# Hybrid decoder layer on eight cores: the first values made while x still arrives, and another order in the gate and query stage

## The chip, the cores and the metric

The kernel runs on one Trainium2 chip, on all eight of its cores. Each core makes 128 of the 1024 tokens; nothing is exchanged between the cores. Core c is given the tokens up to the end of its own block, shifted to the end of a buffer of 1024 with zeros ahead of them, so every core runs the same program. The metric is the device time in microseconds of the slowest core, and a kernel's time is the median of several executions. The engines are TensorE (PE, matmuls), VectorE (DVE), ScalarE (ACT), GpSimd (POOL) and SyncE (SP, which issues most transfers).

## What is computed

One projection of the normalised tokens feeds three groups of heads, whose outputs are gated, joined, projected back, normalised and added to the input:

```python
h = rmsnorm(x, g_pre)
u = h @ w_in          # q_m,k_m,v_m,o_m,z_m (512 each), i_m,f_m (4 each), q_s,k_s,v_s,z_s, q_c,z_c (256 each)
q_m2, k_m2 = split(silu(causal_dwconv(concat(q_m, k_m))))
h_m = mlstm_chunkwise(q_m2, k_m2, v_m, i_m + i_bias, f_m + f_bias)       # 4 heads of 128
y_m = sigmoid(o_m) * head_rmsnorm(h_m) * silu(z_m)
y_s = head_rmsnorm(stick_breaking_attention(q_s, k_s, v_s)) * silu(z_s)   # 4 heads of 64, causal
k_c, v_c = split(rmsnorm(mem, g_mem) @ w_mem_kv)                         # 256 memory tokens
y_c = head_rmsnorm(softmax_attention(q_c, k_c, v_c)) * silu(z_c)         # 4 heads of 64
out = x + rmsnorm(concat(y_m, y_s, y_c) @ w_out, g_post)
```

Each core needs keys and values of all its tokens, but queries and gates of its own 128 alone.

## The kernel before, in words

All matrices are kept as a high and a low part, each rounded to the format that TensorE takes, and a product is the sum of three passes (high by high, low by high, high by low). A **panel** is 256 columns of a weight: 8 k-tiles of 128 rows, 1 MB. ScalarE copies a panel to its high part (`high(name)`, all ScalarE work has line 923), DVE subtracts it to get the low part (`low(name)`, line 1194), and TensorE runs 8 k-tiles times 3 passes over it (`product`, line 494). Panels live in a few homes in SBUF (S0, S1, S2, T, K, H0, H1; the table `HOME`), each fetched when the home's last panel has had its last use. Groups of matmuls share eight PSUM banks (the table `BANK`); a group waits until the one before it in its bank has been copied out (`bank_free`).

Nothing is planned at run time. Each engine has one written list of work, in the order of the code, and the semaphores hold it where something is missing.

*Early stretch.* x comes transposed, in nine pieces on SP's queue (k-tile 0 in two halves of 512 tokens, then one k-tile each), and the 256 columns of the stick-breaking keys (k_s) in four pieces on ScalarE's queue. ScalarE scales each x piece to its high part (`x_high`), DVE makes the low part (`x_low`, line 1183), and TensorE runs the key passes for two halves of the tokens and two halves of the columns in banks 0 to 3 as pieces come. After that come keys and values of the memory (mem_k, mem_v), and then eight tiles of stick-breaking values with the eight columns of the mLSTM gates (v_s0 to v_s7; 128 tokens by 264 columns, 24 matmuls each).

*Norms.* x comes a second time, row by row (xr), and ScalarE and DVE square it for the factors of the norm. The squares are written to banks 4 to 7, which hold nothing then. The factors are turned to a row on TensorE (line 568) and copied by ScalarE (rs_bc), since the keys have their tokens along the row.

*Gate and query stage.* DVE scales the values, scales the keys by rs_bc (line 1252), makes the gates (line 1278 is their running sum, 1232 the low parts of the scaled keys, which SP then moves between partitions, line 397). TensorE makes the own queries (q_s and q_c, the group q_sc), sums the gates (line 574), turns the queries, makes the memory scores (line 664) and, from `key_part(0, 0, 0)` on, the mLSTM keys with the panel k_m0, one third at a time, between these steps. ScalarE's exponentials of the memory scores (pc) end ahead of the first stick-breaking scores (`sb_scores`, lines 619 to 622), one such block for each of four heads. From there on the stick-breaking attention, the mLSTM and the output projection are interleaved on TensorE in the same way.

SP's order in this stage is k_m0, q_s, q_c (after all squares), four moves of keys (each after its low part), q_m0, v_m0. ScalarE has the high copies in the order k_m0, q_s, q_c, row of factors, ..., q_m0, exponentials.

## Time and profile before

| | us |
|---|---|
| three executions | 257.01, 253.68, 257.04 (median 257.01) |
| the profiled execution | 253.87 |
| its slowest core, first to last instruction (span) | 252.2 |
| its fastest core | 246.5 |
| TensorE busy on the slowest core | 238.9 (95%) |
| DVE, ScalarE, GpSimd busy | 157.8, 117.0, 22.8 |

The page and the rows are of core 6, the slowest, unless another core is named. The time of a run stands 1.67 us over the longest span. A matmul counts as busy from its start to its modelled end, so a busy TensorE may still be a slow one; how fast it runs is read from the distance of starts.

### The profile page before, as it was taken

Reading aid. Unit: us, or ns where it says so; the run is one execution under the profiler, and the core shown is the slowest. Engines: PE = TensorE matmul, PEld = TensorE weight load, DVE = VectorE, ACT = ScalarE, POOL = GpSimd, SP = SyncE. Lnnn points to the kernel's source line nnn. Section 1 sums busy time; section 2 is a strip of 40 time slices with the busy share of each in tenths; the row PEclk is TensorE's granted clock in tenths of the full one; section 3 lists DMA queues with packets and bytes.
Section 4 is the critical chain, followed back from the end, with each engine's and each line's share of the span. In section 5 each row is a group of like instructions: output and inputs, shape, how many; then the busy total and the mean of one; then the engine's idle time right before and its main releaser. Section 6 shows DMA issues by size and latency. Waiting matters only on the chain.

```text
span 252.2 us, 3980 instructions; the slowest of 8 cores (246.5 to 252.2 us)
## 1 busy us (share of the span) xinstructions
PE 238.9 (95%) x1635; PEld 217.4 (86%) x1635; DVE 157.8 (63%) x238; ACT 117.0 (46%) x156; POOL 22.8 (9%) x34
## 2 busy tenths in 40 slices
PE   7859999999999979999999999999999999999991
PEld 7638889999999757788699999888988999999890
DVE  0438567647998557375989799149796993224304
ACT  2638488447372192514326266311555757530312
POOL 4000000000000000000000000000000007994000
PEclk9997999999999988999999999999999999999998
DMA  5999999996015810000048040900092777500002
GB/s 118 327 197 355 340 324 342 326 325 196 0 44 125 259 74 3 0 0 3 0 134 368 0 166 3 329 8 0 0 335 29 302 243 261 169 0 1 3 0 83
DMA packets 9377, 36.50 MB, mean 145 GB/s; under 512 B 1040, under 2 KB 3088, under 8 KB 6800
## 3 DMA queue, kind: packets, MB, share of 16 engines
q1 hardware_dynamic: 8640, 35.17, 41.7%
q10 hardware_dynamic: 720, 1.08, 1.9%
q8 instruction: 13, 0.21, 0.3%
q14 instruction: 4, 0.03, 0.0%
HBM read 34.68 MB, written 0.52 MB: 140 GB/s over the span
## 4 chain that ended last, share of the span: by engine, by line
PE 76%; DMA 9%; DVE 9%; issue 2%; ACT 2%; SPq 1%; DVEq 0%
PE ps L494 55%; DMA x_raw<-in_x_t 6%; DMA w_raw<-in_w_in 3%; PE ps L640 3%; PE ps L736 3%; PE ps L887 2%; PE ps L896 2%; DVE ks_low L1232 2%; DVE w_lo L1194 2%; PE ps L651 2%; PE ps L620 1%; PE ps L655 1%; PE ps L632 1%; PE ps L724 1%; PE ps L619 1%
## 5 line engine op out<-in xcount | busy, mean ns | idle before, releaser
L494 PE MATMUL ps<-ht,w_hi 128*128 128x512 f32 x192 | 51.0, 414 | 4.0 <-ACT ht L923 4.0
L494 PEld LDWEIGHTS ps<-ht,w_hi 128*128 128x128 f32 x192 | 36.7, 199 | 12.8 <-ACT ht L923 3.5
L494 PE MATMUL ps<-w_hi,ht 128*128 128x256 f32 x320 | 42.7, 285 | 0.0
L494 PEld LDWEIGHTS ps<-w_hi,ht 128*128 128x128 f32 x320 | 39.9, 191 | 0.2
L923 ACT ACTIVATE w_hi<-w_raw 128x2048 fp32r<-128x2048 f32 (+1 forms) x17 | 27.3, 1608 | 20.7 <-DMA w_raw<-in_w_in 15.1
L1194 DVE TENSOR_TENSOR w_lo<-w_raw,w_hi 128x2048 fp32r<-128x2048 f32 x12 | 27.5, 2289 | 8.1 <-ACT w_hi L923 7.6
L494 PE MATMUL ps<-ht,w_lo 128*128 128x512 f32 x96 | 24.1, 395 | 0.0
L464 POOL TENSOR_TENSOR w_lo<-w_raw,w_hi 128x512 fp32r<-128x512 f32 x4 | 5.0, 1292 | 205.9 <-ACT w_hi L923 205.9
L494 PE MATMUL ps<-w_lo,ht 128*128 128x256 f32 x160 | 22.5, 283 | 0.0
L494 PEld LDWEIGHTS ps<-ht,w_lo 128*128 128x128 f32 x96 | 17.7, 188 | 3.8 <-issue 0.3
L494 PEld LDWEIGHTS ps<-w_lo,ht 128*128 128x128 f32 x160 | 20.6, 192 | 0.0
L1183 DVE SCALAR_TENSOR_TENSOR ht<-x_raw,pt,ht 128x1024 fp32r<-128x1024 f32 (+1 forms) x9 | 10.4, 1164 | 14.9 <-ACT ht L923 14.9
L923 ACT ACTIVATE sb_room<-ps 128x1024 f32<-128x1024 f32 x8 | 8.1, 1026 | 22.2 <-PE ps L622 11.7
L494 PE MATMUL ps<-wvs_hi,ht 128*128 128x264 f32 x128 | 17.1, 286 | 0.0
L494 PEld LDWEIGHTS ps<-wvs_hi,ht 128*128 128x128 f32 x128 | 16.2, 189 | 0.0
L1434 DVE TENSOR_TENSOR kw<-ps,cols 128x512 f32<-128x512 f32 (+1 forms) x8 | 5.0, 624 | 15.6 <-PE ps L724 15.6
L1362 DVE TENSOR_TENSOR_SCAN sb_room<-sb_room 128x1024 f32<-128x1024 f32 x4 | 9.2, 2288 | 6.4 <-ACT sb_room L923 6.4
L923 ACT ACTIVATE v_m<-ps,rsx 128x256 f32<-128x256 f32 x16 | 7.5, 467 | 11.2 <-PE ps L494 11.1
L1347 DVE SCALAR_TENSOR_TENSOR k_m<-k_m,pt 128x1023 f32<-128x1023 f32 (+2 forms) x9 | 11.5, 1282 | 1.5 <-ACT k_m L923 1.3
L923 ACT ACTIVATE ht<-x_raw,pt 128x1024 fp32r<-128x1024 f32 (+1 forms) x9 | 9.4, 1053 | 5.4 <-DMA x_raw<-in_x_t 5.2
L1375 DVE COPY sb_room<-ps 128x512 f32<-128x512 f32 x8 | 5.5, 690 | 7.3 <-PE ps L632 7.3
L464 POOL TENSOR_TENSOR ht<-x_raw,ht 128x512 fp32r<-128x512 f32 x8 | 10.0, 1293 | 0.0
(261 smaller groups left out, 393.0 us busy)
## 6 DMA issues: line engine op xcount, KB each, us to landing
w_raw<-in_w_in SPq DMA_DIRECT2D x10, 1024.0 KB, 7.3
x_raw<-in_x_t SPq DMA_DIRECT2D x7, 512.0 KB, 14.9
w_raw<-in_w_mem_kv SPq DMA_DIRECT2D x2, 1024.0 KB, 22.6
xr<-in_x SPq DMA_DIRECT2D x2, 1024.0 KB, 32.1
xr<-in_x SPq DMA_DIRECT2D x1, 2048.0 KB, 16.6
wk_raw<-in_w_in SPq DMA_DIRECT2D x2, 1024.0 KB, 7.8
wt_raw<-in_w_in SPq DMA_DIRECT2D x2, 1024.0 KB, 6.1
x_raw<-in_w_out SPq DMA_DIRECT2D x2, 1024.0 KB, 6.2
```

Source lines behind the costliest of these rows:

```text
L464: ins = pool.tensor_tensor(lo[:, ks, :], raw[:, ks, :], hi[:, ks, :].bitcast(F32), ALU.subtract)
L494: last = pe.matmul(dst, stat(i, k), move(j, k), start=(n == 0), stop=(n == 3 * KT - 1))
L640: last = pe.matmul(bank(7, DA, DA * h), share_of(h)[:, P * t:P * t + P], v_s[:, t, DA * h:DA * h + DA], start=(t == 0), stop=(t == NT - 1))
L651: pe.matmul(bank(b, 2 * NQ).rearrange("p (i t) -> p i t", i=2), w_part(panel, 0)[:, k, P * a:P * a + P], ht[:, :, k, tok], start=(k == 0), ...
L736: last = pe.matmul(bank(5, VW, VW * i), kw[:, r % 2, 2 * j + i, :], v_m[p][:, t, i, :], start=(t == 0 and i == 0), stop=(t == OWN - 1 and ...
L887: ins = pe.matmul(bank(BANK["out_b"], PW, PW * a), y_part(k, i), w_part(panel, j)[:, k, :], start=(first and k == ks[0] and n == 0 and a = ...
L923: return act.activation(dst, src, f, **kwargs)
L1183: dve.scalar_tensor_tensor(out=ht[:, 1, k, tok], in0=x_raw[:, k, tok], scalar=pt[:, PT_GPRE + k:PT_GPRE + k + 1], in1=ht[:, 0, k, tok].bit ...
L1194: dve.tensor_tensor(w_part(name, 1), w_raw(name), w_part(name, 0).bitcast(F32), ALU.subtract).then_inc(w_lo, 1)
L1347: ins = dve.scalar_tensor_tensor(out=o, in0=src[:, max(first - back, 0):width - back], scalar=w, in1=o, op0=ALU.mult, op1=ALU.add)
L1362: chain(dve.tensor_tensor_scan(keep[:, S - 1::-1], keep[:, S - 1::-1], keep[:, S - 1::-1], 1.0, ALU.mult, ALU.bypass))
L1375: dve.tensor_copy(share_of(h)[:, HALF * part:HALF * part + HALF], bank(6)).then_inc(t_copied, 1)
```

## The change

It makes the values of the first four token tiles (v_s0 to v_s3) together with the keys. They get banks 4 to 7; the squares are therefore written in place, over the rows that they square. Their weights come in four pieces on SP's queue, between the pieces of x, and ScalarE and DVE make high and low parts piece by piece. The key weights, the value weights and x are laid out so that each piece is one block in DRAM. The homes of mem_k and mem_v are exchanged; q_s, q_c and k_m0 are fetched and copied in this order; q_m0 is copied after the exponentials and not before them; the low part of k_m0 is made after that of the queries, and the third and fourth low part of the scaled keys later; and one copy of a turned block goes ahead of a query scaling.

```diff
-HOME = {"k_s": "S0", "mem_k": "S1", "mem_v": "S2", "v_s": "T", "k_m0": "S1", "q_s": "S2", "q_c": "S0", "q_m0": "S2",
+HOME = {"k_s": "S0", "mem_k": "S2", "mem_v": "S1", "v_s": "T", "q_s": "S2", "q_c": "S0", "k_m0": "S1", "q_m0": "S2",
...
-BANK |= {f"v_s{t}": t % 4 for t in range(NT)}
+BANK = {...} | {f"v_s{t}": 4 + t for t in range(NT // 2)}
+BANK |= {"mem_k0": 0, "mem_k1": 1, "mem_v0": 2, "mem_v1": 3} | {f"v_s{t}": t % 4 for t in range(NT // 2, NT)}
...
@@ SP
             for n, (k, tok) in enumerate(X_PARTS):
-                sp.dma_start(x_raw[:, k, tok], x_t[:, k, tok]).then_inc(s_xt[n], 16)
+                sp.dma_start(x_raw[:, k, tok], x_t[k][:, tok]).then_inc(s_xt[n], 16)
+                if n % 2 == 0 and n < KT:
+                    ks = slice(n, n + 2)
+                    sp.dma_start(w_raw("v_s")[:, ks, :], w_vs[n // 2]).then_inc(s_vs[n // 2], 16)
...
-            panel("k_m0")
             panel("q_s")
             sp.wait_ge(sq_act, 5)
             sp.wait_ge(sq_dve, 5)
             panel("q_c")
-            for h in range(H):
+            panel("k_m0")
+            def keys_moved(h):
                 sp.wait_ge(ks_lowed, h + 1)
                 sp.dma_start(...)
+            keys_moved(0)
+            keys_moved(1)
             panel("q_m0")
+            keys_moved(2)
+            keys_moved(3)
             panel("v_m0")
@@ TensorE
+            def early_values(first, end):
+                for t in range(NT // 2):
+                    if first == 0:
+                        open_group(f"v_s{t}")
+                    last = product(bank(BANK[f"v_s{t}"], VSW), lambda i, k: htp[i][:, k, P * t:P * t + P],
+                                   lambda j, k: w_part("v_s", j)[:, k, :], WEIGHTS_MOVE, "v_s", first, end)
+                    if end == 3 * KT:
+                        last.then_inc(pj_done, 1)
...
-                for i, ready in enumerate((hi_done, lo_done)):
-                    for half in range(2):
+                for half in range(2):
+                    for i, ready in enumerate((hi_done, lo_done)):
                         pe.wait_ge(ready, k + 2 if k else half + 1)
                         for a in range(2):
                             keys_of(half, a, 2 * k + i, 2 * k + i + 1)
+                    if half == 0:
+                        if k % 2 == 0:
+                            pe.wait_ge(vs_hi, k // 2 + 1)
+                        early_values(2 * k, 2 * k + 2)
                 if k in (4, 6):
-                    keys_low(k // 2 - 2)
+                    low_passes(k - 4, k - 2)
...
-            for t in range(NT):
+            for t in range(NT // 2, NT):
                 tokens(f"v_s{t}", ("v_s",), t)
                 if t == 5:
                     pe.wait_ge(factors_ready, 1)
+                    for b in range(4, 8):
+                        pe.wait_ge(bank_free[b], 1)
@@ ScalarE
-                chain(func(ps[:, 4 * HALF:6 * HALF], src, ACT.Square, accum_out=ssx[:, t:t + 1]))
+                chain(func(src, src, ACT.Square, accum_out=ssx[:, t:t + 1]))
...
+            high("mem_v")
+            act.wait_ge(s_x[0], 16)
+            squares(xr_45[:, 0, :], 4)
             for half in range(2):
                 for a in range(2):
                     copy_group(f"k_s{half}{a}", ...)
-            high("mem_v")
-            high("v_s")
-            act.wait_ge(s_x[0], 16)
-            squares(xr_45[:, 0, :], 4)
...
@@ DVE, after the low part of the queries
+            low("k_m0")
...
             sb_scan(2)
+            sb_turned(1, 1)
             conv_scale("q", 0)
-            sb_turned(1, 1)
```

What this does to the lists of the engines at the three places that matter:

TensorE at the first piece of x (`ht` is x, `w0` the key weights, `wvs` the value weights). Before:

```order
L494 MATMUL ps<-ht_49,w0_hi_51 128x512 [waits hi_done,ks_hi]
L494 MATMUL ps<-ht_49,w0_hi_51 128x512
L494 MATMUL ps<-ht_49,w0_hi_51 128x512 [waits hi_done]
L494 MATMUL ps<-ht_49,w0_hi_51 128x512
L494 MATMUL ps<-ht_49,w0_hi_51 128x512 [waits lo_done]
L494 MATMUL ps<-ht_49,w0_hi_51 128x512
L494 MATMUL ps<-ht_49,w0_hi_51 128x512 [waits lo_done]
L494 MATMUL ps<-ht_49,w0_hi_51 128x512
```

With the change:

```order
L500 MATMUL ps<-ht_49,w0_hi_51 128x512 [waits hi_done,ks_hi]
L500 MATMUL ps<-ht_49,w0_hi_51 128x512
L500 MATMUL ps<-ht_49,w0_hi_51 128x512 [waits lo_done]
L500 MATMUL ps<-ht_49,w0_hi_51 128x512
L500 MATMUL ps<-wvs_hi_60,ht_49 128x264 [waits vs_hi]
L500 MATMUL ps<-wvs_hi_60,ht_49 128x264 x7
L500 MATMUL ps<-ht_49,w0_hi_51 128x512 [waits hi_done]
L500 MATMUL ps<-ht_49,w0_hi_51 128x512
L500 MATMUL ps<-ht_49,w0_hi_51 128x512 [waits lo_done]
L500 MATMUL ps<-ht_49,w0_hi_51 128x512
```

Both passes of the first half of the tokens, and eight value matmuls, now stand ahead of the second half.

ScalarE from the gates to the exponentials (`w2` is the q_m0 panel before, `w1` the k_m0 panel with the change, `pc` the exponentials). Before:

```order
L923 ACTIVATE k_stack_71<-k_s_78 64x1024 [waits ks_scaled] x4
L923 ACTIVATE fabs_120<-fabs_120 128x32 [waits fabs_ready,consts_ready]
L923 ACTIVATE fabs_120<-fabs_120,onec_136 128x32 [waits self_act]
L923 ACTIVATE q_twice_113<-ps,rsx_138 128x4x64 [waits pj_done]
L923 ACTIVATE q_twice_113<-ps,rsx_138 128x4x64
L923 ACTIVATE sq_126<-ps,rsx_138 128x256
L923 ACTIVATE q_hi_98<-ps 128x512 [waits qt_ready,qt_done]
L923 ACTIVATE q_c_115<-ps 128x256
L923 ACTIVATE w2_hi_57<-w2_raw_59 128x2048 [waits s_raw_S2]
L923 ACTIVATE pc_91,sums_142<-ps,nmx_141 128x256 [waits mx_ready]
```

With the change:

```order
L943 ACTIVATE k_stack_71<-k_s_78 64x1024 [waits ks_scaled] x4
L943 ACTIVATE w1_hi_54<-w1_raw_56 128x2048 [waits s_raw_S1]
L943 ACTIVATE fabs_120<-fabs_120 128x32 [waits fabs_ready,consts_ready]
L943 ACTIVATE fabs_120<-fabs_120,onec_136 128x32 [waits self_act]
L943 ACTIVATE q_twice_113<-ps,rsx_138 128x4x64 [waits pj_done]
L943 ACTIVATE q_twice_113<-ps,rsx_138 128x4x64
L943 ACTIVATE sq_126<-ps,rsx_138 128x256
L943 ACTIVATE q_hi_98<-ps 128x512 [waits qt_ready,qt_done]
L943 ACTIVATE q_c_115<-ps 128x256
L943 ACTIVATE pc_91,sums_142<-ps,nmx_141 128x256 [waits mx_ready]
```

No panel copy stands between the turned queries and the exponentials any more; that of k_m0 now stands ahead of the gates.

DVE around the scaling of the keys (`w1` k_m0, `w2` q_s, `w0` q_c; `gt` and `v_s` are the two halves of one value tile's scaling). Before:

```order
L1194 TENSOR_TENSOR w1_lo_55<-w1_raw_56,w1_hi_54 128x2048 [waits self_dve,w_hi]
L1238 TENSOR_SCALAR gt_118<-ps,rsx_138 128x8 [waits pj_done]
L1239 TENSOR_SCALAR v_s_90<-ps,rsx_138 128x256
L1194 TENSOR_TENSOR w2_lo_58<-w2_raw_59,w2_hi_57 128x2048 [waits self_dve,w_hi]
L1238 TENSOR_SCALAR gt_118<-ps,rsx_138 128x8 [waits pj_done]
L1239 TENSOR_SCALAR v_s_90<-ps,rsx_138 128x256
L1194 TENSOR_TENSOR w0_lo_52<-w0_raw_53,w0_hi_51 128x2048 [waits self_dve,w_hi]
L1252 TENSOR_TENSOR k_s_78<-k_s_78,rs_bc_95 128x1024 [waits ks_copied,bc_ready]
L1252 TENSOR_TENSOR k_s_78<-k_s_78,rs_bc_95 128x1024
```

With the change:

```order
L1221 TENSOR_TENSOR w2_lo_58<-w2_raw_59,w2_hi_57 128x2048 [waits self_dve,w_hi]
L1266 TENSOR_SCALAR gt_118<-ps,rsx_138 128x8 [waits pj_done]
L1267 TENSOR_SCALAR v_s_90<-ps,rsx_138 128x256
L1277 TENSOR_TENSOR k_s_78<-k_s_78,rs_bc_95 128x1024 [waits self_dve,ks_copied,bc_ready]
L1277 TENSOR_TENSOR k_s_78<-k_s_78,rs_bc_95 128x1024
L1266 TENSOR_SCALAR gt_118<-ps,rsx_138 128x8 [waits pj_done]
L1267 TENSOR_SCALAR v_s_90<-ps,rsx_138 128x256
L1221 TENSOR_TENSOR w0_lo_52<-w0_raw_53,w0_hi_51 128x2048 [waits self_dve,w_hi]
```

The keys are scaled after one low pass and not after three; the q_c pass and one value tile now follow them, ahead of the gates.

## Rows read from the trace of the kernel before

**Rows 1.** The page, first line: the slowest core's span, and the range over the cores.
```profile
span 252.2 us, 3980 instructions; the slowest of 8 cores (246.5 to 252.2 us)
```

**Rows 2.** Waits of TensorE, core 6: waiting line, releaser, total, times, longest.
```profile
PE ps L494 <- ACT ht L923: 4.0, 2, 2.8
...
PE ps L619 <- ACT pc L923: 1.3, 1, 1.3
PE ps L640 <- DVE sb_room L1375: 0.6, 1, 0.6
```

**Rows 3.** Timeline, core 6, key stretch: start, length, instruction, idle before and releaser.
```profile
9.68 6.16 PE L494 MATMUL ps<-ht,w_hi 128*128 128x512 f32 x24 [1.11 <-ACT ht L923]
...
17.48 1.15 ACT L923 ACTIVATE ht<-x_raw,pt 128x1024 fp32r<-128x1024 f32 x1 [4.20 <-DMA x_raw<-in_x_t]
...
32.85 3.79 PE L494 MATMUL ps<-ht,w_lo 128*128 128x512 f32 x16
...
36.47 2.08 PE L494 MATMUL ps<-mt,w_hi 128*128 128x256 f32 x16
```

**Rows 4.** Windows, core 6: length, busy per engine, granted clock, DMA share, GB/s.
```profile
4.00:8.00 4.00, 4.00 (x36) 4.00 (x36) 0.00 (x0) 1.28 (x1) 0.00 (x0) 1.00 0.81 158
...
9.68:36.47 26.79, 23.95 (x96) 18.70 (x97) 18.06 (x22) 16.95 (x23) 0.00 (x0) 0.94 0.98 313
...
12.00:16.00 4.00, 3.83 (x16) 2.40 (x14) 2.56 (x3) 1.15 (x1) 0.00 (x0) 1.00 0.92 167
...
36.00:40.00 4.00, 4.00 (x33) 3.90 (x32) 0.67 (x1) 3.57 (x4) 0.00 (x0) 1.00 1.00 340
...
92.00:96.00 4.00, 4.00 (x13) 2.89 (x14) 0.96 (x1) 3.97 (x7) 0.00 (x0) 0.65 0.00 0
```

**Rows 5.** Timeline, core 6, TensorE at two value tiles and the turned factors.
```profile
47.98 2.12 PE L494 MATMUL ps<-wvs_hi,ht 128*128 128x264 f32 x16
...
50.91 2.12 PE L494 MATMUL ps<-wvs_hi,ht 128*128 128x264 f32 x16
...
65.54 1.25 PE L568 MATMUL ps<-ident,rsx 128*128 128x128 f32 x10
```

**Rows 6.** Timeline, core 6, gate and query stage.
```profile
80.11 0.30 PE L574 MATMUL ps<-lf,tri 128*128 128x28 f32 x2
...
86.24 0.17 DVE L1309 TENSOR_SCALAR nmx<-mx 128x4 f32<-128x4 f32 x1
...
87.66 1.92 ACT L923 ACTIVATE w_hi<-w_raw 128x2048 fp32r<-128x2048 f32 x1 [5.19 <-DMA w_raw<-in_w_in]
...
91.45 0.49 PE L619 MATMUL ps<-k_stack,q_hi 128*128 128x512 f32 x1 [1.31 <-ACT pc L923]
...
100.74 0.40 PE L619 MATMUL ps<-k_stack,q_hi 128*128 128x512 f32 x1
```

**Rows 7.** Timeline, core 4 (the fastest), TensorE: gate sums, first and second scores.
```profile
77.57 0.30 PE L574 MATMUL ps<-lf,tri 128*128 128x28 f32 x2
...
87.44 0.40 PE L619 MATMUL ps<-k_stack,q_hi 128*128 128x512 f32 x1
...
95.03 0.40 PE L619 MATMUL ps<-k_stack,q_hi 128*128 128x512 f32 x1
```

**Rows 8.** Timeline, core 6, ScalarE and DVE from the last squares to the gates.
```profile
53.25 1.03 ACT L923 ACTIVATE ps<-xr 128x1024 f32<-128x1024 f32 x1 [4.07 <-DMA xr<-in_x]
...
59.89 0.23 DVE L1238 TENSOR_SCALAR gt<-ps,rsx 128x8 f32<-128x8 f32 x1 [0.91 <-PE ps L494]
...
60.66 2.29 DVE L1194 TENSOR_TENSOR w_lo<-w_raw,w_hi 128x2048 fp32r<-128x2048 f32 x1
...
62.23 1.92 ACT L923 ACTIVATE w_hi<-w_raw 128x2048 fp32r<-128x2048 f32 x1 [1.04 <-DMA w_raw<-in_w_in]
...
68.80 2.35 DVE L1252 TENSOR_TENSOR k_s<-k_s,rs_bc 128x1024 f32<-128x1024 f32 x2
...
76.56 0.41 DVE L1278 TENSOR_TENSOR_SCAN cols<-ones,lf 128x7 f32<-128x7 f32 x4
```

88 lines of the change are left out of this document (47 added, 41 removed).

## The prediction

> **What bounds the kernel now.** I read the cores first: eight spans from 246.5 to 252.2 us [rows 1], and the slowest sets the time. The waits of TensorE name, apart from its start, three places where it stands still on that core, core 6: 4.0 us for the x of the keys, 1.3 us for the exponentials of the memory attention, 0.6 us for a copied block of the stick-breaking weights [rows 2]. Elsewhere it runs in order without a gap, so what the change is worth is read at these places.
>
> The timeline shows the first one. The keys run from 9.68 to 36.47 [rows 3]. At full clock sixteen such matmuls take 3.62 us (32.85 to 36.47), 0.226 each, so the 96 need 21.7 us of the 26.8; the other 5.1 are waits and a lower clock. ScalarE there stood 4.20 us before 17.48, waiting for a piece of x [rows 3]. The windows say why: this core received 158 GB/s from 4 to 8 us and 167 from 12 to 16, against 340 later [rows 4].
>
> The second place is the query stage. On core 6 TensorE goes from the gate sums (80.11) to the first scores (91.45) in 11.34 us and from there to the second (100.74) in 9.29 [rows 6]. Core 4, which does not wait there, takes 9.87 and 7.59 [rows 7]. On core 6 ScalarE's weight copy at 87.66 had waited 5.19 us for a panel [rows 6], and the exponentials stood queued behind it; after the wait the granted clock was 0.65 in 92 to 96 [rows 4]. From the second scores to the end both cores take 151.4 us (252.2 - 100.74; 246.5 - 95.03), so what is won ahead of the second scores stays won unless a new wait arises.
>
> **Early values.** Four of the eight value tiles leave the stretch behind the memory projections and run between the key passes, on banks 4 to 7. A tile costs 2.93 us (47.98 to 50.91 [rows 5]): 11.7 us for four, 0.122 a matmul. Early work becomes 21.7 + 11.7 = 33.4 us; the first piece of x adds some 0.3, since its first value pass stands behind a DVE pass. From 9.68 this ends at 43.4 if nothing is late. The two engines that feed it had 18.06 (DVE) and 16.95 us (ScalarE) of work in those 26.79 [rows 4]; the four added passes on each, even at the 2.29 us of a whole panel's low pass [rows 8], make 27.2 and 26.1, under 33.4. That is the cover; it fails only if x comes late.
>
> x does come later: 1.08 MB of value weights (128 x 2112 x 4 bytes) now stand among its pieces on SP's queue. Ahead of the third and fourth pieces stand 0.54 MB of them, 3.2 us at 167 GB/s or 1.6 at 340 [rows 4]; TensorE needs a piece 1 us later than before for each piece ahead (eight value matmuls), so up to 2.5 us of waiting are possible. Against that stand the contiguous blocks. No row shows their price: at the lower bound they change nothing, at the other end the early stretch runs at 340 GB/s, and then the 0.63 MB of 4 to 8 us (158 GB/s for 4 us) take 1.9 us and the start moves 2.1 us forward. The early end is thus between 41.4 and 46; I take 44.0, nearest to the row of the start as it is. Before, the same work was done at 36.47 + 11.7 = 48.2. Gain **4.2 us**.
>
> ScalarE now copies the key groups behind a square and a weight copy, and the memory projections need the first key bank. A square is 1.03 us [rows 8]; between 0 and 2 us, and I take 0, because the last key group ends 2 us (16 value matmuls) ahead of the early end. Squares written in place cost what they cost now, within 0.1 us.
>
> **From the early end to the gate sums.** From 36.47 to the turned factors at 65.54 lie 29.07 us [rows 3, 5]; without the four tiles 17.35. From there to the gate sums at 80.11 [rows 6] lie 14.57. TensorE is ready at 44.0 + 17.35 + 14.57 = 75.9. The sums need the gates from DVE, and here the change puts a wait: ScalarE copies the q_c weights ahead of the row of factors. That panel is fetched when all squares are done, and its copy began at 62.23 after a wait for the transfer [rows 8]. The bytes ahead of it are the same in sum, so I keep 62.23. Then 1.92 for its copy and 1.03 for the row of factors (a pass over 128x1024 with one end in PSUM, as the square at 53.25) give 65.2. From the scaled keys to the end of the gate scans DVE took 8.17 us (68.80 to 76.97), and now holds in between also the scaling of one value tile (0.77, from 59.89 to the low pass at 60.66) and one low pass (2.29) [rows 8]: 65.2 + 8.17 + 3.06 = 76.5, 76.6 with the hand-over. TensorE waits **0.7 us**. An earlier early end would not help here; earlier transfers would.
>
> **Query stage.** The q_m0 copy leaves its place ahead of the exponentials, and its panel is fetched after two of the four moved keys, so the 1.47 us (11.34 - 9.87) and the slow clock's 1.70 (9.29 - 7.59) should go: **-3.2 us**. In exchange DVE does the k_m0 low pass (2.29) right behind the low part of the queries, and the third part of that key group needs it: between 0 and 2.29 us. The pass starts about when TensorE starts the second part, whose eight matmuls (1.8 us) cover most of it: I take **+0.55 us**. The maxima queue behind it on DVE. Those of the memory scores were ready at 86.41 [rows 6], 6.3 us after the gate sums; 2.29 later at most is 8.6, and the exponentials take 1.87 (89.58 to 91.45), together 10.5 against TensorE's 9.87 + 0.55 = 10.4: no wait worth counting. Two low parts of keys move behind the maxima; their heads are scored only after the second scores. The k_m0 panel is now fetched behind q_c's: one panel of 1.05 MB at 340 GB/s after 62.23 is 65.3, when ScalarE has the row of factors and four key stacks still ahead of its copy. The turned block that TensorE waits 0.6 us for [rows 2] is now copied ahead of a query scaling: **-0.6**.
>
> **Sum.** -4.2 + 0.7 - 3.2 + 0.55 - 0.6 = -6.7, so 252.2 becomes 245.5. The profiled execution was 253.87 us, 1.67 over its span: **247.2 us**. That execution lies at the low end of the times shown (253.68 to 257.04, median 257.01); I take the number as it is, because the spread of the cores comes from the early stretch, which gets slack.
>
> **Rivals.**
> *The transfers run at 340 GB/s from the start.* The early end is 41.4 (-6.8 in place of -4.2), the q_c panel comes 4 us earlier and the gate wait goes: 247.2 - 2.6 - 0.7 = 243.9. For it: the slow windows are just those of the strided first pieces. Against it: pieces strided in the same way came at 313 GB/s in the mean of the key stretch [rows 4]. The Trainium skill, HBM Reference, Specifications, gives each of two cores on one stack about 358 GB/s; by it the start would move 2.2 us and this case end at 243.8. The 340 of this core agrees with that figure, and its 158 shows that something else than the share holds the early stretch. Chance 0.17.
>
> *The fill starves.* The added weights hold x up by as much as the values fill, the early end stays at 48.2, and only the query stage gains (its gate wait then vanishes): 247.2 + 4.2 - 0.7 = 250.7. For it: the 167 GB/s stretch lies at the pieces that get 0.54 MB put ahead. Against it: behind the last piece 8.4 us of work remain (one piece 2.8, low passes 5.6), which catches up. The Trainium skill, DMA: Bandwidth & Descriptors, Rules for kernel authors, asks for 1 MiB or more a transfer for full bandwidth; by it the four quarter-size transfers of the change cost rate, and the time would be this rival's 250.7. The row of 9.68 to 36.47 does not bear it out: x comes in it in half-size pieces, at 313 GB/s together with what follows. Chance 0.12.
>
> *A new wait at the gate sums.* If the q_c panel lands 2 us later, TensorE waits 2.7 us in place of 0.7, and as after the wait at 91.45 the clock falls, which cost 1.70: 247.2 + 2.0 + 1.7 = 250.9. For it: ScalarE's order holds the factors behind that transfer. Against it: same bytes ahead. Chance 0.11.
>
> *Slower.* Eight cores reading dense blocks collide, and the 6.3 MB of the early stretch (4.2 of x, 2.1 of the two weights) come at 167 GB/s in place of 313 [rows 4]: 37.8 in place of 20.2 us. All that queues behind, the q_c panel too, is 17.6 us later; the gate sums are at 94.1 in place of 80.11, less the 3.2 of the later stages: 252.2 + 10.8 + 1.7 = 264.7. It decides against the change once the gates pass 83.3, a delay of 6.8 us, that is below 234 GB/s in the mean. No row holds such a rate for long. Chance 0.05.
>
> The forecast keeps 0.55, with 245.5 to 249.5 as its own range. All but the slow case and the edges of the others lie in **243.2 to 251.5**. A measurement of this kernel tells about 2% from no change. All cases but the last lie over 2% under 257.01, but the lowest time shown is 253.68, against which 250.7 and 250.9 are under 2%; half of those two cases and a little of the forecast's upper end count as no change: faster 0.78, same 0.17, slower 0.05.
>
> **What would show it.** In the timeline, memory projections starting at 44 (41.4 or 48 for the rivals), with 192 key and value matmuls ahead of them and no wait above 1.5 us; the gate sums at 76 to 77 with a wait for DVE under 1 us; first scores some 10.4 us behind, the second 7.6 behind those, without a wait for the exponentials; a granted clock of 1.0 from 16 to 24 us and in the query stage; and 151 us from the second scores to the end. The cores' spans should lie closer together. It is wrong if the 4 to 16 us windows fall under 230 GB/s, or if TensorE waits over 2 us at the gate sums.

## The result, and the profile after

The changed kernel takes **250.63 us** in the median of six executions (250.25 to 251.23); six of the kernel before, the first three among them, give 254.84 (253.68 to 257.04). The ratio is **0.984, with a 95% interval of 0.980 to 0.988**: 1.6% faster, inside the 2% named above as no change. The forecast was 247.2; the time lies at the upper end of the range, where the rivals "the fill starves" (250.7) and "a new wait" (250.9) stood. Executions with a die at a lower clock, or far above the fastest, are left out of the medians and means below, but in the set of the first four experiments, where the second die ran lower every time, the spans of the first die's four cores are compared and not the times.

First line of the page of the changed kernel, which answers to [rows 1]:

```profile
span 249.3 us, 3982 instructions; the slowest of 8 cores (244.8 to 249.3 us)
```

The waits of TensorE on that core, core 0 (columns as in [rows 2]):

```profile
PE ps L535 <- POOL ident L445: 1.6, 1, 1.6
PE ps L594 <- DVE cols L1305: 1.3, 1, 1.3
PE ps L500 <- ACT ht L943: 1.1, 1, 1.1
PE ps L500 <- DVE ht L1210: 1.0, 2, 0.5
```

Two waits of [rows 2] are gone, the 1.3 us for the exponentials and the 0.6 us for the turned block. The wait for x has fallen from 4.0 to 2.1 us (L943 and L1210 together). A new one stands at the gate sums, L594. Its timeline on TensorE answers to [rows 3, 5, 6]:

```profile
10.45 1.50 PE L500 MATMUL ps<-ht,w_hi 128*128 128x512 f32 x4 [1.07 <-ACT ht L943]
...
46.21 1.00 PE L500 MATMUL ps<-mt,w_hi 128*128 128x256 f32 x7
...
63.57 1.25 PE L588 MATMUL ps<-ident,rsx 128*128 128x128 f32 x10
...
79.64 0.41 PE L594 MATMUL ps<-lf,tri 128*128 128x28 f32 x2 [1.34 <-DVE cols L1305]
...
80.94 3.49 PE L500 MATMUL ps<-ht,w_hi 128*128 128x512 f32 x8
...
91.15 0.40 PE L639 MATMUL ps<-k_stack,q_hi 128*128 128x512 f32 x1
...
98.74 0.40 PE L639 MATMUL ps<-k_stack,q_hi 128*128 128x512 f32 x1
```

The early end, where the memory projections start, is 46.21 in place of the forecast 44.0. From there to the turned factors are 17.36 us (17.35 forecast), from the gate sums to the first scores 11.51 (10.42 forecast), to the second 7.59 (7.59), to the end 150.6. The windows of this core (columns as in [rows 4]) show the rate and the clock:

```profile
4.00:8.00 4.00, 4.00 (x29) 4.00 (x29) 0.00 (x0) 0.74 (x1) 0.00 (x0) 1.00 0.82 239
12.00:16.00 4.00, 3.57 (x22) 2.90 (x21) 1.52 (x2) 1.71 (x3) 0.00 (x0) 1.00 1.00 306
44.00:48.00 4.00, 4.00 (x33) 3.92 (x33) 1.24 (x2) 0.75 (x2) 0.00 (x0) 1.00 0.18 41
80.00:84.00 4.00, 4.00 (x19) 3.30 (x19) 3.53 (x9) 0.87 (x2) 0.00 (x0) 0.66 0.78 280
84.00:88.00 4.00, 4.00 (x21) 2.41 (x20) 3.73 (x9) 0.35 (x1) 0.00 (x0) 0.92 0.00 0
```

The windows at 158 and 167 GB/s of [rows 4] are gone on this core: 239 and 306 here. They are not gone on every core: core 5 still had 162 GB/s from 4 to 8 us, which is under the 230 that the prediction named as a sign of being wrong. But the transfers nearly stop in 44 to 48 us (41 GB/s), where they ran at 337 on core 6 before. And behind the wait at 79.64 the granted clock is 0.66 and 0.92 (a part of each window at 1.2 and not 2.4 GHz), so that eight matmuls take 3.49 us in place of 2.0.

What makes the gates late is on ScalarE, DVE and SP of the same core (rows answering to [rows 8]):

```profile
44.46 0.37 SPq L388 DMA_DIRECT2D xr<-in_x  x1
...
57.69 0.33 SPq L371 DMA_DIRECT2D w_raw<-in_w_in  x1
...
54.41 1.23 DVE L1203 SCALAR_TENSOR_TENSOR xr<-xr 128x1024 f32<-128x1024 f32 x1 [8.14 <-DMA xr<-in_x]
...
56.47 1.06 ACT L943 ACTIVATE xr<-xr 128x1024 f32<-128x1024 f32 x1
...
65.58 1.92 ACT L943 ACTIVATE w_hi<-w_raw 128x2048 fp32r<-128x2048 f32 x1 [4.57 <-DMA w_raw<-in_w_in]
67.40 1.00 ACT L943 ACTIVATE rs_bc<-ps 128x1024 f32<-128x1024 f32 x1
```

SP issued the same two transfers earlier on core 6 of the kernel before, the squares' x and the q_c panel:

```profile
36.67 0.37 SPq L386 DMA_DIRECT2D xr<-in_x  x1
...
56.12 0.33 SPq L372 DMA_DIRECT2D w_raw<-in_w_in  x1
```

The last part of x for the squares goes into the slot of the key weights, so SP issues it only when the last key group is done: at 44.46, against 36.67 before, and by then the queue has run dry. It lands at 54.41 (53.25 before), the squares end at 57.6, the q_c panel is fetched behind them (57.69) and its copy begins at 65.58 in place of 62.23, and the row of factors waits behind it in ScalarE's order.

The other cores differ mostly in the early end, 43.98 to 48.34. Core 5, the last, had stood 3.54 us for one piece of x, and ran at a clock of 0.57 around it (ScalarE's timeline and a window of that core):

```profile
18.11 1.15 ACT L943 ACTIVATE ht<-x_raw,pt 128x1024 fp32r<-128x1024 f32 x1 [3.54 <-DMA x_raw<-in_x_t]
16.00:20.00 4.00, 3.91 (x15) 2.90 (x13) 0.71 (x1) 1.89 (x3) 0.00 (x0) 0.57 0.96 327
```

### The profile page after: what moved, and what is told of

Its sections match the earlier page's. It is cut to its first block, busy times and chain, and to the rows that moved or that the text cites. A ratio compares the mean times of both kernels' runs of the same rounds, so it can differ in the third digit from the quotient of the medians.

```text
span 249.3 us, 3982 instructions; the slowest of 8 cores (244.8 to 249.3 us)
## 1 busy us (share of the span) xinstructions
PE 238.5 (96%) x1635; PEld 216.9 (87%) x1635; DVE 157.4 (63%) x241; ACT 117.0 (47%) x159; POOL 22.8 (9%) x34
## 4 chain that ended last, share of the span: by engine, by line
PE 79%; DMA 8%; DVE 5%; ACT 4%; issue 1%; SPq 1%; DVEq 0%; ACTq 0%
PE ps L500 57%; DMA x_raw<-in_x_t 5%; DMA w_raw<-in_w_in 3%; PE ps L660 3%; PE ps L756 3%; PE ps L907 2%; PE ps L916 2%; PE ps L671 2%; PE ps L652 1%; ACT xr L943 1%; PE ps L640 1%; PE ps L675 1%; PE ps L744 1%; PE ps L639 1%; DVE ks_low L1260 1%
## 5 line engine op out<-in xcount | busy, mean ns | idle before, releaser
L500 PEld LDWEIGHTS ps<-ht,w_hi 128*128 128x128 f32 x192 | 35.0, 193 | 10.0 <-DVE ht L1210 2.3
L943 ACT ACTIVATE w_hi<-w_raw 128x2048 fp32r<-128x2048 f32 (+1 forms) x17 | 27.3, 1607 | 17.8 <-DMA w_raw<-in_w_in 9.4
L1210 DVE SCALAR_TENSOR_TENSOR ht<-x_raw,pt,ht 128x1024 fp32r<-128x1024 f32 (+1 forms) x9 | 10.5, 1164 | 15.8 <-ACT ht L943 15.8
L500 PE MATMUL ps<-wvs_hi,ht 128*128 128x264 f32 x128 | 17.7, 286 | 0.0
L500 PEld LDWEIGHTS ps<-wvs_hi,ht 128*128 128x128 f32 x128 | 17.0, 189 | 0.7
L943 ACT ACTIVATE sb_room<-ps 128x1024 f32<-128x1024 f32 x8 | 8.1, 1026 | 18.4 <-PE ps L652 10.5
L943 ACT ACTIVATE v_m<-ps,rsx 128x256 f32<-128x256 f32 x16 | 7.5, 466 | 10.9 <-PE ps L500 10.8
L943 ACT ACTIVATE ht<-x_raw,pt 128x1024 fp32r<-128x1024 f32 (+1 forms) x9 | 9.5, 1050 | 5.0 <-DMA x_raw<-in_x_t 5.0
L1203 DVE SCALAR_TENSOR_TENSOR xr<-xr 128x1024 f32<-128x1024 f32 x4 | 4.9, 1221 | 8.6 <-DMA xr<-in_x 8.5
```

Of the source, the lines that this page charges most:

```text
L500: last = pe.matmul(dst, stat(i, k), move(j, k), start=(n == 0), stop=(n == 3 * KT - 1))
L943: return act.activation(dst, src, f, **kwargs)
L1210: dve.scalar_tensor_tensor(out=ht[:, 1, k, tok], in0=x_raw[:, k, tok], scalar=pt[:, PT_GPRE + k:PT_GPRE + k + 1], in1=ht[:, 0, k, tok].bit ...
```

## The experiments

**What is compared.** Each set of kernels ran on one chip with the kernel before beside it, so from set to set only what is measured against the kernel before is compared. The table holds means over the cores of the profiled execution (the first die's four cores in the rows marked with a star, eight in the others). "Early end" is the start of the memory projections; 11.7 us are added in brackets where the four value tiles come later. "Lost" is the time from the first key matmul to there, less 21.7 us of key matmuls (and 11.7 of values where they are early). The changed kernel stands twice, from two sets: its early end differs by 0.7 us between them, so differences of that size are not read.

| kernel | first key matmul | early end | lost | wait at gates, longest |
|---|---|---|---|---|
| before | 9.68 | 35.57 (47.3) | 4.2 | none |
| after | 9.80 | 46.10 | 2.9 | 1.34 |
| after, beside its variants | 10.51 | 46.76 | 2.9 | 1.02 |
| after, strided * | 11.32 | 49.92 | 5.2 | 0.29 |
| before, q_m0 moved * | 9.98 | 35.52 (47.2) | 3.8 | none |
| before, dense * | 9.35 | 33.28 (45.0) | 2.2 | none |
| before, dense, q_m0 moved | 9.25 | 33.11 (44.8) | 2.2 | none |
| after, q_c behind * | 9.43 | 46.03 | 3.2 | none |
| after, keys in turn | 10.19 | 44.88 | 1.3 | 0.78 |
| after, low passes early | 9.80 | 45.11 | 1.9 | 1.36 |
| after, these three | 9.96 | 44.53 | 1.2 | none |
| these three, longer warm-up | 12.06 | 45.94 | 0.5 | none |
| best, no early values | 9.38 | 32.19 (43.9) | 1.1 | none |

Two theories stood against each other. One: the early values fill TensorE's waits, as the prediction has it, and only the late q_c panel spoils the gain. The other: the dense layout makes the early gain, and the values fill nothing, because their weights hold x back. The runs speak for the second.

### The dense layout alone, and the change without it

The change with the layout undone (x_t, w_ks and w_vs are stored as before):

```diff
-sp.dma_start(x_raw[:, k, tok], x_t[k][:, tok])
+sp.dma_start(x_raw[:, k, tok], x_t[:, k, tok])
-sp.dma_start(w_raw("v_s")[:, ks, :], w_vs[n // 2])
+sp.dma_start(w_raw("v_s")[:, ks, :], w_vs[:, ks, :])
-act.dma_start(w_raw("k_s")[:, ks, :], w_ks[n])
+act.dma_start(w_raw("k_s")[:, ks, :], w_ks[:, ks, :])
```

> The kernel after, with the pieces of x and of the two weights read as strided parts of larger arrays again, as before. Theory (the dense layout is what lifted the slow windows of the first 16 us): the windows of 4 to 8 and 12 to 16 us fall back towards 160 GB/s on most cores, TensorE waits 2 to 3 us more for x, the memory projections start at 47 to 50 in place of 44 to 48.3, and the time is 252.5 to 254. Rival (the layout does nothing; the slow windows before were chance or start-up): 250 to 251.5 with the windows as after. A third reading, that the value weights in the queue starve the keys whatever the layout, would show as windows at 310 GB/s with waits as after.

And the kernel before with the layout alone (x and key weights; the values stay late):

```diff
-sp.dma_start(x_raw[:, k, tok], x_t[:, k, tok])
+sp.dma_start(x_raw[:, k, tok], x_t[k][:, tok])
-act.dma_start(w_raw("k_s")[:, ks, :], w_in[IN_PANELS.index("k_s")][:, ks, :])
+act.dma_start(w_raw("k_s")[:, ks, :], w_ks[n])
```

> The kernel before, with the dense layout of x and of the key weights alone. Theory: its slow windows go, the early end falls by 2 to 3 us on the cores that waited, but a later panel still ends the wait of the query stage on some cores, so the time falls by less: 252 to 254 against 254.84. Rival (layout does nothing): 254 to 255.5. Second rival (the transfers, not TensorE, carry the query stage's panel, and come earlier as a whole): 251 to 252, with the wait for the exponentials gone as well.

The window of 4 to 8 us on core 1, the change strided and then the kernel before dense, each with the start of the memory projections:

```profile
4.00:8.00 4.00, 4.00 (x25) 4.00 (x25) 0.00 (x0) 1.28 (x1) 0.00 (x0) 1.00 0.88 125
48.79 1.48 PE L500 MATMUL ps<-mt,w_hi 128*128 128x256 f32 x11
```

```profile
4.00:8.00 4.00, 4.00 (x30) 4.00 (x30) 0.00 (x0) 1.18 (x2) 0.00 (x0) 1.00 0.99 287
33.50 2.08 PE L494 MATMUL ps<-mt,w_hi 128*128 128x256 f32 x16
```

On the first die's cores the change strided got 253, 125, 190 and 171 GB/s in that window, the kernel before dense 261, 287, 258 and 240. The kernel before strided (the run with the moved q_m0 panel, of the same set) got 132, 207, 268 and 120. The mean span of these cores was 251.66 for the kernel before (7 executions), 251.24 for the change without the layout (9) and **249.03** for the layout alone (6). So the layout is worth some 2.6 us by itself; the 0.4 of the rest of the change without it is no more than the spread of these means (0.2 and 0.4). The kernel before stands at 249.8 to 250.3 on these cores in the other sets, so only differences within this set count. Read with the table: early values lose 5.2 us strided where the kernel before loses 4.2 and 3.8 (one core of the four lost 10.2, the others 2.2 to 4.5), and 2.9 dense where the layout alone loses 2.2. In neither is a gain from the filling to be seen. The layout did not remove the wait for the q_m0 panel: core 2 of the kernel before, dense, stood 1.85 us ahead of its first scores.

```profile
90.16 0.62 PE L619 MATMUL ps<-k_stack,q_hi 128*128 128x512 f32 x1 [1.85 <-ACT pc L923]
```

### The q_m0 panel moved, alone

The kernel before with this one part of the query stage (the low pass and the transfer move in the same way, behind the first key scaling and two moved keys):

```diff
             func(q_c[:, :, :]..., bank(4, PW), ACT.Copy).then_inc(q_ready, 1)
-            high("q_m0")
             act.wait_ge(mx_ready, 1)
...
             turned_shares(0)
+            high("q_m0")
             sb_keep(1)
```

> The kernel before, with only the q_m0 panel's copy, low pass and transfer moved behind the exponentials, as the change does. Forecast of the prediction: up to 3.2 us on a core that waited there (first scores 11.34 and second 9.29 become 9.9 and 7.6), none on a core that did not; the slowest core is one that waited, so the time is 251.5 to 253. Rival (the wait only moves, to the gates or to a later copy): 254 to 255.5, with an interval over 1.00.

TensorE on core 0, gate sums, first and second scores:

```profile
81.73 0.30 PE L578 MATMUL ps<-lf,tri 128*128 128x28 f32 x2
...
91.60 0.40 PE L623 MATMUL ps<-k_stack,q_hi 128*128 128x512 f32 x1
...
99.19 0.40 PE L623 MATMUL ps<-k_stack,q_hi 128*128 128x512 f32 x1
```

9.87 and 7.59, and so on every one of the eight cores (9.85 to 9.88, 7.58 to 7.61): the wait for the exponentials is gone and did not come back elsewhere. The first die's mean span falls by 0.7 us (251.66 to 250.93, 5 executions), which is within its spread, its slowest core by 3.1 in the mean (255.43 to 252.30): it is a gain of the late cores, as expected.

### The q_c copy behind the row of factors

```diff
             high("q_s")
-            high("q_c")
             act.wait_ge(bc_done, 1)
             func(rs_bc[:, :], ps[:, 4 * HALF:6 * HALF], ACT.Copy).then_inc(bc_ready, 1)
             func(rm_bc[:, :], bank(6, NM), ACT.Copy).then_inc(bc_ready, 1)
+            high("q_c")
```

> The kernel after, with ScalarE's copy of the q_c weights put behind the copies of the row of factors. Theory (the gate sums are late because ScalarE stands in order behind the q_c transfer): the factors' copy starts at once behind the turned factors, 1 to 2.5 us earlier; DVE's gate scans end 2 us or more ahead of TensorE, the wait for them (1.34 us on the slowest core, 0.6 on another) and the lower clock behind it (1.1) vanish, and each core takes 10.4 us from the gate sums to the first scores. The time falls by the excess of the slowest core only, since other cores are held by a late early end: 249 to 250.3 against 250.6. Rival (the q_c copy, now some 1 us later, becomes the wait, at the last product of the queries): a new wait of TensorE of 0.5 to 1.5 us there and a time of 250.5 to 251.5.

ScalarE, DVE and TensorE on core 0:

```profile
64.15 1.25 PE L588 MATMUL ps<-ident,rsx 128*128 128x128 f32 x10
65.44 1.03 ACT L943 ACTIVATE rs_bc<-ps 128x1024 f32<-128x1024 f32 x1 [4.37 <-PE ps L588]
...
77.25 0.41 DVE L1305 TENSOR_TENSOR_SCAN cols<-ones,lf 128x7 f32<-128x7 f32 x4
...
78.72 0.30 PE L594 MATMUL ps<-lf,tri 128*128 128x28 f32 x2
...
89.14 0.40 PE L639 MATMUL ps<-k_stack,q_hi 128*128 128x512 f32 x1
```

The factors' copy now starts on TensorE's word (1.29 us behind the turned factors in place of 3.83), the scans end 1.1 us ahead of the gate sums, and gate sums to first scores is 10.42. All four cores take 14.57 to 14.58 us from the turned factors to the gate sums. So it was ScalarE's order behind the q_c transfer that held the gates. The slack is smaller than the 2 us expected. The first die's mean span is 247.93 (6 executions), 3.7 below the kernel before in this set, where the layout alone is 2.6 below it.

### Weights in turn, low passes early, and both

The key weights come on SP's queue, each piece ahead of the x that needs it:

```diff
                 if n % 2 == 0 and n < KT:
                     ks = slice(n, n + 2)
+                    if n:
+                        sp.dma_start(w_raw("k_s")[:, ks, :], w_ks[n // 2]).then_inc(s_ks[n // 2], 16)
...
-            for n in range(KT // 2):
-                ks = slice(2 * n, 2 * n + 2)
-                act.dma_start(w_raw("k_s")[:, ks, :], w_ks[n]).then_inc(s_ks[n], 16)
+            act.dma_start(w_raw("k_s")[:, 0:2, :], w_ks[0]).then_inc(s_ks[0], 16)
```

> The kernel after, with the second to fourth piece of the key weights (0.75 MB) issued on SP's queue, each ahead of the first x piece that needs it, in place of all at the start on ScalarE's queue. Theory (the early stretch is late because x pieces come late behind weights that are not yet needed): the second and third feature tile of x land 1 to 2 us earlier, TensorE's waits for x fall by as much, the mean early end goes from 46.1 to 44.5 to 45.5, and the time is 249 to 250. Rival (the pieces only change places, since all are needed in the end and the rate is the same): the last x piece lands as before, the early end and the time stay: 250.2 to 251. Second rival (one queue carries less than two): a later last piece and 251 to 252.

Each pair's low passes stand right behind it (the same on DVE):

```diff
-                if k in (4, 6):
-                    low_passes(k - 4, k - 2)
-            low_passes(4, KT)
+                if k % 2:
+                    low_passes(k - 1, k + 1)
```

> The kernel after, with the low passes of each pair of feature tiles (2.8 us of TensorE work) right behind that pair in place of two pairs later, on DVE as well. Theory (TensorE had too little ready work while x was late, and 5.6 us too much behind the last piece): the waits at the third to sixth piece are filled, the clock stays at 1.0 in 8 to 24 us, the mean early end goes from 46.1 to 43.5 to 44.5; the wait for the gates stays or grows to 1 to 2.5 us on the cores with the earliest end, so the time is 248.5 to 249.5. Rival (DVE's low passes now come just before they are needed and TensorE waits for DVE in place of x): early end 46 to 47, time 250.5 to 252.

Both, with the q_c copy behind the factors:

> The kernel after, with three edits: the key weights in turn, the low passes right behind their pair, and the q_c copy behind the factors' copies. Theory: an early end of 43.3 to 44.5 on every core (9.6 + 33.7 of matmuls), 17.4 us to the turned factors, 14.6 to the gate sums without a wait, 10.4 and 7.6 to the second scores, 150.7 to the end: 244 to 245.5 of span, 246 to 247.5 of time. Rival (an earlier early end is given back at the gates, since the squares' x copy and the q_c panel do not come earlier): a wait for the gates of 1 to 2 us again, 248 to 249.5.

And the changed kernel beside them:

> The kernel after, unchanged, beside its variants on the same chip. Every theory: the ratio to the kernel before as measured, 0.984, within its interval of 0.980 to 0.988.

| kernel | time, us | mean span, us | ratio to before, 95% interval |
|---|---|---|---|
| before | 254.68 | 249.8 | |
| after | 250.05 | 247.0 | 0.986 (0.979 to 0.993) |
| keys in turn | 249.46 | 245.9 | 0.981 (0.976 to 0.986) |
| low passes early | 249.62 | 246.2 | 0.982 (0.976 to 0.987) |
| all three | 249.26 | 245.2 | 0.981 (0.976 to 0.987) |

The intervals overlap, so the times do not tell the variants apart; the mean spans (of all cores and executions) do, by 0.9 to 1.8 us from the changed kernel. Each of the two single edits shortens the lost time (1.3 and 1.9 in place of 2.9), as its theory has it. With the keys in turn ScalarE copies the fourth piece of x at 14.23 us in the mean of the cores in place of 15.85, so x was late behind weights that were not yet needed. That the low passes help says that TensorE had too little ready work; their early end, 45.1, misses the 43.5 to 44.5 expected. The waits at the gates stay in both; TensorE of the second on core 3:

```profile
79.07 0.41 PE L593 MATMUL ps<-lf,tri 128*128 128x28 f32 x2 [1.36 <-DVE cols L1304]
```

All three together have the lowest mean early end and no gate wait on any core, and still miss their 246 to 247.5; the time is that of the rival, but not by its wait. TensorE's first key matmul on core 0, and its window:

```profile
10.44 1.68 PE L502 MATMUL ps<-ht,w_hi 128*128 128x512 f32 x4 [1.71 <-ACT ht L944]
12.00:16.00 4.00, 4.00 (x17) 3.53 (x16) 3.27 (x5) 2.72 (x5) 0.00 (x0) 0.62 0.98 320
```

Core 0 idled for 1.71 us between the warm-up and the first x, its clock was 0.62 in 12 to 16, and it took 35.8 us to its early end; core 5, after 2.01 us idle and with a clock of 0.65, took 35.7; core 4 started at 8.79 without that idle time and took 34.2. On these slowest cores the rest of the loss lies in the first piece.

### A longer warm-up

```diff
-WARM_UP = 24
+WARM_UP = 36
```

> The kernel with all three edits of the run before, and 36 warm-up matmuls on TensorE in place of 24 (0.13 us each, so about 1.6 us longer). Theory (what still holds the slowest cores is the first piece: it came at 10.4 to 10.6 us on cores whose TensorE had then stood still for 1.7 to 2.0 us, and they ran at a granted clock of 0.62 in 12 to 16 us, which cost 1.6 us more than the cores that started at 8.8 to 9.6): no idle time above 0.5 us ahead of the first key matmul, a clock of 1.0 from 8 to 20 us on all cores, 34.2 us from the first key matmul to the memory projections everywhere, an early end of at most 44.9; the cores that could start early lose up to 1.5 us and have the slack for it. Time 247.3 to 248.5. Rival (the late start alone counts, the clock does not): 249 to 249.5 as the run before; it would also be so if the longer warm-up only delays every core.

TensorE on core 0, and the warm-up of the kernel without this edit, on core 4:

```profile
1.59 10.59 PE L537 MATMUL ps<-ident 128*128 128x128 f32 x72 [1.59 <-POOL ident L447]
11.94 1.19 PE L502 MATMUL ps<-ht,w_hi 128*128 128x512 f32 x4
```

```profile
1.59 7.34 PE L537 MATMUL ps<-ident 128*128 128x128 f32 x48 [1.59 <-POOL ident L447]
```

249.13 us, ratio 0.977 (0.968 to 0.986): a miss, and the time of the rival, that the longer warm-up only delays every core. The length was misread. Each of these float32 products is two matmuls in the trace (48 for 24), so 12 more cost about 3.2 us and not 1.6, and every core started at 11.2 to 12.6. The clock part of the theory held: from the first key matmul to the early end all cores now take 33.82 to 33.90 us, where they took 34.2 to 35.8. So the slow clock had cost the late cores some 1.6 us (35.8 against 34.2 without the edit), and the later start took away what its absence gave.

### The values late again

The kernel before with the layout and the moved q_m0 panel, that is the two edits shown above together and nothing else of the change:

> The kernel before, with the dense layout and the moved q_m0 panel together, so the change without the early values (and without the moved k_m0 panel and squares). Theory of the prediction (the early values fill TensorE's waits and are worth some 3 us beyond the layout): 252.5 to 253.5. Rival that the runs so far point to (the values fill waits that the dense layout has mostly removed, and their weights hold x back by as much): 250 to 251, equal to the kernel after within 0.5 us. Third (the early values cost time): 248.5 to 249.5.

**248.88 us, ratio 0.978 (0.968 to 0.987)**, so the third reading. Its page begins:

```profile
span 246.3 us, 3980 instructions; the slowest of 8 cores (245.0 to 246.3 us)
```

The mean span of its four executions is 246.0 us, against 247.1 and 247.0 in the two sets of the changed kernel (6 and 3 executions); that is 3.9 below the kernel before of its set, where the changed kernel is 2.7 below that of its own. It has no gate wait, its memory projections start at 32.45 to 33.68, and its first scores come 9.87 us behind the gate sums. The intervals of the two ratios overlap, so the times show only that the early values, with the orders that came with them, gain nothing; that the whole costs about 1 us is what the mean spans point to. How much of it is the values' own stays open, for the changed kernel with the q_c copy behind, which has no gate wait either, is 3.7 below the kernel before of its set. By stage, in the means of the profiled executions (1.5 us apart), the changed kernel has its early end 1.3 us later (46.10 against 44.8), the gate sums 0.3, the first scores 0.7 (the k_m0 low pass and the clock behind the gate wait), and gains 0.8 behind the second scores (the turned block).

ScalarE's copy of the fourth x piece (k-tile 2) shows what holds the early end. On core 0, in the changed kernel and then without early values:

```profile
15.96 1.15 ACT L943 ACTIVATE ht<-x_raw,pt 128x1024 fp32r<-128x1024 f32 x1 [2.11 <-DMA x_raw<-in_x_t]
```

```profile
12.90 1.15 ACT L927 ACTIVATE ht<-x_raw,pt 128x1024 fp32r<-128x1024 f32 x1 [1.05 <-DMA x_raw<-in_x_t]
```

In the mean of the cores it starts at 15.85 and at 12.28, and in the changed kernel it waits for the transfer on all eight. So the piece comes 3.6 us later where the value weights stand in the queue, and only sixteen value matmuls (2.0 us) stand ahead of it to fill that time.

The kernel with the three edits and the longer warm-up, with the values made late again:

```diff
             panel("mem_v")
+            for n in range(KT // 2):
+                sp.dma_start(w_raw("v_s")[:, 2 * n:2 * n + 2, :], w_vs[n]).then_inc(s_vs[n], 16)
...
-                early_values(LOW + n, LOW + end)
...
-            for t in range(NT // 2, NT):
+            for t in range(NT):
                 tokens(f"v_s{t}", ("v_s",), t)
```

> The kernel with all three edits and the longer warm-up, but with the values of the first 512 tokens made behind the memory projections again and their weights fetched behind those of the memory values; all other orders as in it. Theory (with x no longer held back, TensorE needs the values as filling, since key matmuls alone are done faster than x arrives): memory projections at 32.5 to 34.5, that is 44.2 to 46.2 when 11.7 us of values are added, 0 to 1.5 us worse than the early values; time 248 to 250. Rival (the value weights among the x pieces cost what the filling gives): the same within 0.4 us, 247.3 to 248.5.

257.22 us, ratio 1.009 (1.006 to 1.013): no answer to its question, since another wait took it. ScalarE and TensorE on core 0:

```profile
31.75 1.97 PE L503 MATMUL ps<-ht,w_lo 128*128 128x512 f32 x8
37.68 1.06 ACT L941 ACTIVATE xr<-xr 128x1024 f32<-128x1024 f32 x1 [2.52 <-DMA xr<-in_x]
38.95 2.04 ACT L941 ACTIVATE k_s<-ps 128x512 f32<-128x512 f32 x3
39.69 1.62 PE L503 MATMUL ps<-mt,w_hi 128*128 128x256 f32 x6 [5.97 <-issue]
```

The memory projections take the bank of the first key group, and the change had put the copy of that group behind a square on ScalarE, which here waits for its x until 37.68. The prediction had taken 0 for this order out of a bound of 0 to 2 us; with the values early it is 0, with the values late it is 5.5 to 6.1 on the eight cores. The keys themselves ran from 11.71 to 33.7, 22.0 us, which with 11.7 is 33.7, as with early values (33.9).

### The best of it

The kernel without early values of above, the key weights in turn, low passes behind their pair, the memory products waiting piece by piece, and the turned block ahead of the query scaling:

```diff
+                if n in (2, 4, 6):
+                    sp.dma_start(w_raw("k_s")[:, n:n + 2, :], w_ks[n // 2]).then_inc(s_ks[n // 2], 16)
...
+                    if panel == "mem_k" and n < LOW and n % 2 == 0:
+                        pe.wait_ge(m_lo, k + 1)
...
-                if k in (4, 6):
-                    keys_low(k // 2 - 2)
+                if k % 2:
+                    keys_low(k // 2)
...
-            conv_scale("q", 0)
             sb_turned(1, 1)
+            conv_scale("q", 0)
```

> The kernel of the run without early values (dense layout and moved q_m0 panel on the kernel before), with the key weights fetched in turn, each key pair's low pass right behind it, the first memory products waiting for each piece of the memory's low part in place of all eight, and the turned block copied ahead of the query scaling. Theory (keys alone need no filling once x comes in dense blocks and in the order of use): 21.7 to 22.2 us from the first key matmul to the memory projections in place of 23.1 to 24.4, which start at 31 to 32.3; 29.07, 14.57, 9.87 and 7.59 as in that run, without a wait for the gates (they were ready 3 us ahead); 150.9 to the end; the time 247.0 to 248.0. Rival (the memory inputs, which come behind x, are the next limit): memory projections at 32.5 to 33.5 with gaps for their pieces, and 248.3 to 249.3.

**246.79 us (246.60 to 246.92), ratio 0.966 (0.961 to 0.970)**: 3.4% faster than before, clear of the changed kernel's interval, and 0.2 us under the 247.0 to 248.0 expected. TensorE on core 7, the slowest:

```profile
10.71 4.08 PE L502 MATMUL ps<-ht,w_hi 128*128 128x512 f32 x16 [1.66 <-ACT ht L926]
...
30.96 1.97 PE L502 MATMUL ps<-ht,w_lo 128*128 128x512 f32 x8
32.96 2.17 PE L502 MATMUL ps<-mt,w_hi 128*128 128x256 f32 x16
```

22.25 us from the first key matmul to the memory projections, near the 21.7 to 22.2 expected; what is left on this core is its first piece of x. Over the cores it is 21.9 to 23.8, and on the early cores the rival's mechanism holds, though not its time: on core 6, which started at 8.39, TensorE and ScalarE show

```profile
28.32 3.31 ACT L926 ACTIVATE mt<-m_raw,pt 128x256 fp32r<-128x256 f32 x8 [1.74 <-DMA m_raw<-in_mem_t]
31.54 2.73 ACT L926 ACTIVATE k_s<-ps 128x512 f32<-128x512 f32 x4
32.21 2.18 PE L502 MATMUL ps<-mt,w_hi 128*128 128x256 f32 x16 [1.72 <-ACTq L950]
```

The memory input comes late, its copies hold ScalarE until 31.6, and the copy that frees the first key bank stands behind them. The early cores lose their lead there, and the time is set by the late ones.

The nearest kernel with early values is the one with all three edits: its layout, key weights and low passes are the same, and behind its first key matmul the timeline shows no wait of TensorE for x on any core. It shows none in the best kernel either, so with these orders there is no wait left to fill: the early end is 44.5 with early values and 43.9 without, no further apart than the changed kernel is from itself. What does separate them is the 0.55 us of the k_m0 low pass (10.42 against 9.87 to the first scores). Early values in these orders without that low pass were not tried.

## Why the prediction was off

*Early values, -4.2 us: the step that failed.* On the slowest core the early end moved from an equivalent 48.2 to 46.21, not to 44.0; 0.8 of the 2.2 us missed are a later start (10.45), 1.4 lie behind it. The step took TensorE's 33.4 us of work as filling for the waits; the two-by-two of layout and values shows the lost time to be no shorter with the filling than without. The price stood in the prediction's own paragraph on x coming later (up to 2.5 us): taken in full it gives 45.9, and the eight cores have 46.1 in the mean. The fourth x piece, 3.6 us later against 2.0 us of value work ahead of it, shows where it was paid. What gained was the layout, which I had left at "No row shows their price": some 2.5 us of early end (35.57 to 33.11 without early values).

*The start.* The rival by which the rate of 340 GB/s moves the start 2.1 us forward was half right: the slow windows went on seven cores of eight (in the other set's execution 173 and 191 GB/s stand on two), the start did not move (9.68 and 9.80 in the mean). The Trainium skill, DMA: Bandwidth & Descriptors, Latency and other measured facts, says that rows a large power of two apart in DRAM lower the rate, with 207 GB/s at 512 KiB, 103 at 4 MiB and 214 once these are padded, and advises to pad the rows or to lay the tiles out contiguously. By its figure at 512 KiB a loss at a smaller distance was not to be expected. Here x's rows were 32 KiB apart, and in 4 to 8 us the kernel before got 120 to 268 GB/s strided (with the moved q_m0 panel) and 240 to 287 dense (first die, one set); no run separates the distance of the rows from other effects of the layout, nor x from the weights. The Trainium skill's advice of 1 MiB or more a transfer (DMA: Bandwidth & Descriptors, Rules for kernel authors), weighed in the prediction, was not tested by itself; the windows of 12 to 28 us on core 0, in which dense quarter-size pieces landed among half-size ones, had 306 to 355 GB/s.

*Gate wait, +0.7 us: right in kind, too small.* "The bytes ahead of it are the same in sum, so I keep 62.23" was the wrong step. Not bytes but a release set it: the squares' x is issued when the last key group is done, which the change moves back by nearly 8 us. The queue idles, the copy of the q_c panel starts at 65.58, the wait is 1.34 us and the slow clock behind it costs 1.1 more, which the sum had at nothing. The copy order experiment takes all of it away. Of the 3.35 us, 1.6 come from the later squares (q_c issued at 57.69 in place of 56.12); the rest is a slower transfer (7.9 us from issue to copy in place of 6.1), and that this is the k_m0 panel, fetched now beside q_c, is argued and was not tried. The path behind q_c was right: from the scaling of the keys to the end of the scans DVE took 11.1 us (68.44 to 79.58), 11.2 forecast (whose end, 65.2 + 8.17 + 3.06, is 76.4 and not 76.5).

*Query stage, -3.2 us, and +0.55 for the k_m0 low pass: right.* The moved q_m0 panel alone gives 9.87 and 7.59 on all cores; in the changed kernel a core without a gate wait takes 10.41 to 10.52, that is 0.55 and a little more (on core 4 TensorE waits 0.48 us for that low pass). On the slowest core the new clock loss hides it.

*The turned block, -0.6 us: right in kind, 0.8 measured:* 150.66 in the mean from the second scores to the end against 151.48. *Squares in place, 0:* right in their length (1.06 against 1.03 us), and right for the copies behind them in this kernel only.

*The sum.* The slowest span went from 252.2 to 249.3, -2.9 in place of -6.7. By step on those two cores (core 6 before, core 0 after): early end -2.0, to the gate sums +1.5, to the first scores +0.2, to the second -1.7, to the end -0.9. The range held because it reached to the rivals, not because its terms were right: the largest came out at half its size, and the gate wait at twice. The time is a mixture of two of the rivals, each with half its mechanism, and that it fell within the range is luck. The chance of 0.78 for "faster by over 2%" leaned on the forecast's gain and on the median of the first three executions, 257.01; with six the median is 254.84, and the gain is 1.6%.

## What to carry to other kernels

Work that fills a wait for transfers, but brings transfers of its own into the same queue, makes that wait longer too: price the added bytes at the point where the queue is late, and first try the order and the layout of what is already there. When a step moves back, look for every buffer that its end releases and for the transfer that is issued on it, for a queue that runs dry shows up two stages later. And undo a change part by part even where the whole is faster: here the early values, with the orders that came with them (the late gates among them), cost about 1 us of mean span, and two smaller parts alone, the layout and the moved q_m0 panel, make the better kernel.

## What was not expected of the hardware

Pieces cut out of larger arrays came at 120 to 268 GB/s in 4 to 8 us in the kernel before, the same pieces as dense blocks at 240 to 287 on the same die; single cores of the later dense kernels had 162 to 191 even so. A core whose TensorE idled for 1.7 us between warm-up and first product ran the window of 12 to 16 us at a granted clock of 0.62, between the two levels of 0.5 (1.2 GHz) and 1.0 (2.4 GHz); its key stretch took 1.6 us more than that of a core without the idle time, about as much again as the idle time itself.
